# Prompt scan in two alternating half chains, and a store and weight loads placed behind the S5 loads

### Which function is being tuned?

```python
def s5_direction(u, s0, lam_re, lam_im, log_dt, b_re, b_im, c_re, c_im, d, reverse):
    ...
    a = jnp.broadcast_to(lam_bar, bu.shape)
    _, s = lax.associative_scan(_combine, (a, bu), reverse=reverse, axis=1)
    y = jnp.einsum('blgp,ghp->blgh', s, c_mat).real + d.astype(f32).reshape(N_S5_GROUPS, S5_GROUP) * uf
    return y.reshape(bsz, n, D_S5), s[:, last]

def token_mixer(h, s0_f, s0_b, grid_w, lp):
    z = h @ lp['w_in'] + lp['b_in']
    ...
    v = jax.nn.gelu(y_f + y_b)
    v = v * jax.nn.sigmoid(v @ lp['w_glu'] + lp['b_glu'])
    ya = v @ lp['w_proj_a']
    ...
    merged = jax.nn.sigmoid(g_a) * ya + jax.nn.sigmoid(g_b) * yb
    return merged @ lp['w_out'] + lp['b_out'], sf, sb
```

### Which lines change?

The prompts' scan step of 512 elements becomes two of 256, one for groups 0 to 31 and one for groups 32 to 63, each with semaphores of its own. The second runs four chunks behind the first, and their operations alternate. The copies are split in the same way, and Y's groups of the first half wait only for the first chain. On SyncE's queue the store of the kernel matrix goes behind the last S5 loads; on GpSimd's, the first projection weights and one adaLN tile go behind the last four loads of v.

```diff
+P_LAG = 4
@@ sp
+        for gb in range(4, 8):
+            load_z(gb)
         e.wait_ge(w0_in, 1024)
         ld(dr.w0, W0R[:], w0_out)
-        for gb in range(4, 8):
-            load_z(gb)
@@ pool
-        for gb in range(4):
+        for gb in range(8):
             load_v(gb)
         load_to(tile_no["ada", 6] + 1)
-        for gb in range(4, 8):
-            load_v(gb)
@@ pe
         def y(hf, lo, hi):
-            e.wait_ge(*((kept_p, 8) if hf == 0 else (kept_s, 32)))
             if hf == 0:
                 e.wait_ge(w0_in, 1024)
-                e.wait_ge(scan_p, 128)
+            else:
+                e.wait_ge(kept_s, 32)
             for gb in range(lo, hi):
+                if hf == 0 and gb % 4 == 0:
+                    e.wait_ge(kept_p[gb // 4], 8)
@@ act
-        def keep_p(blk):
-            e.wait_ge(scan_p, 4 * (4 * blk + 4))
-            s0 = 4 * blk % 8
-            copy(ZS[:].rearrange("p r (q a) g b -> p r q a g b", q=4)[:, :, :, blk], RP[:, s0:s0 + 4].rearrange("p s r q g -> p r q g s")).then_inc(kept_p, 1)
+        def keep_p(h, blk):
+            e.wait_ge(scan_p[h], 4 * (4 * blk + 4))
+            s0, gs = 4 * blk % 8, slice(32 * h, 32 * h + 32)
+            copy(ZS[:].rearrange("p r (q a) g b -> p r q a g b", q=4)[:, :, :, blk, gs], RP[:, s0:s0 + 4, :, :, gs].rearrange("p s r q g -> p r q g s")).then_inc(kept_p[h], 1)
...
-        keep_p(4)
+        keep_p(0, 4)
+        keep_p(1, 3)
         ua(1, 6)
         ua(1, 7)
-        keep_p(5)
-        keep_p(6)
-        keep_p(7)
+        for blk in range(5, 8):
+            keep_p(0, blk)
+            keep_p(1, blk - 1)
+        keep_p(1, 7)
+        e.wait_ge(kept_p[1], 8)
         y(0)
@@ dve
-        def scan_p_steps(c0, c1):
-            for c in range(c0, c1):
-                cur, nxt = RP[:, c % 8], RP[:, (c + 1) % 8]
...
+        def scan_p_rounds(r0, r1):
+            for r in range(r0, r1):
+                steps = [(h, c, slice(32 * h, 32 * h + 32)) for h, c in ((0, r), (1, r - P_LAG)) if 0 <= c < 32]
+                for h, c, gs in steps:
+                    if c:
+                        e.wait_ge(scan_p[h], 4 * c)
+                    e.tensor_tensor(out=T1P[:, :, :, gs], in0=RP[:, c % 8, :, :, gs], in1=Ab[:, :, :, gs], op=ALU.mult).then_inc(scan_p[h], 1)
+                for h, c, gs in steps:
+                    e.tensor_tensor(out=T2P[:, :, :, gs], in0=RP[:, c % 8, ::-1, :, gs], in1=Bbc[:, :, :, gs], op=ALU.mult).then_inc(scan_p[h], 1)
+                for h, c, gs in steps:
+                    e.wait_ge(scan_p[h], 4 * c + 2)
+                    e.tensor_tensor(out=T2P[:, :, :, gs], in0=T1P[:, :, :, gs], in1=T2P[:, :, :, gs], op=ALU.add).then_inc(scan_p[h], 1)
+                for h, c, gs in steps:
+                    e.wait_ge(scan_p[h], 4 * c + 3)
+                    if c >= 7 and (c + 1) % 4 == 0:
+                        e.wait_ge(kept_p[h], (c + 1 - 8) // 4 + 1)
+                    e.tensor_tensor(out=RP[:, (c + 1) % 8, :, :, gs], in0=T2P[:, :, :, gs], in1=zslot(c, 0)[:, :, :, gs], op=ALU.add).then_inc(scan_p[h], 1)
...
-        scan_p_steps(7, 32)
+        scan_p_rounds(7, 32 + P_LAG)
```

More of the change, by code:

```diff
@@ L428, in build_program @@
     eps_set = sem("eps_set")
-    bn_half, bn_done, sd_done, rs_done, nb_done, ln_done = [{k: sem(n + k) for k in KINDS} for n in ("bn_half_", "bn_done_", "sd_done_", "rs_done_", "nb_done_", "ln_done_")]
-    scan_p, kept_p, scan_s, kept_s = [sem(n) for n in ("scan_p", "kept_p", "scan_s", "kept_s")]
+    bn_half, bn_done, sd_done, rs_done = [{k: sem(n + k) for k in KINDS} for n in ("bn_half_", "bn_done_", "sd_done_", "rs_done_")]
+    nb_done, ln_done = [{k: sem(n + k) for k in ("A", "J2")} for n in ("nb_done_", "ln_done_")]
+    scan_p, kept_p = sems("scan_p", 2), sems("kept_p", 2)
+    scan_s, kept_s = sem("scan_s"), sem("kept_s")
     y_forward = sem("y_forward")
@@ L1367, in act @@
         kern(4)
-        keep_p(0)
+        keep_p(0, 0)
         for q in range(14, 16):
@@ L1373, in act @@
         wy(10)
-        keep_p(1)
+        keep_p(0, 1)
+        keep_p(1, 0)
         wy(11)
@@ L1378, in act @@
         ua(1, 0)
-        keep_p(2)
+        keep_p(0, 2)
+        keep_p(1, 1)
         wy(12)
@@ L1384, in act @@
         kern(6)
-        keep_p(3)
+        keep_p(0, 3)
+        keep_p(1, 2)
         ua(1, 3)
@@ L1723, in dve @@
-        scan_p_steps(0, 1)
+        def scan_p_rounds(r0, r1):
[15 more added lines that the diff above has]
+                    e.tensor_tensor(out=RP[:, (c + 1) % 8, :, :, gs], in0=T2P[:, :, :, gs], in1=zslot(c, 0)[:, :, :, gs], op=ALU.add).then_inc(scan_p[h], 1)
@@ L1724, in dve @@
+        scan_p_rounds(0, 1)
         for q in range(8, 14):
             scales("A", 1, q % 8)
-        scan_p_steps(1, 6)
+        scan_p_rounds(1, 6)
         ln_stats(14)
         ln_stats(15)
-        scan_p_steps(6, 7)
+        scan_p_rounds(6, 7)
         scales("A", 1, 6)
         scales("A", 1, 7)
-        scan_p_steps(7, 32)
+        scan_p_rounds(7, 32 + P_LAG)
         ada2(0)
```

### Where does the old version spend its time?

The page is one execution under the profiler, slowest core; times in us unless marked ns, Lnnn a source line. Parts: engine busy times, 40 slices in busy tenths (PEclk is TensorE's granted clock), DMA queues, the critical chain, the costliest instruction groups (busy, mean ns, idle before and its releaser), DMA issues.

```text
span 1305.8 us, 20544 instructions; the slowest of 8 cores (1288.8 to 1305.8 us)
## 1 busy us (share of the span) xinstructions
PE 1025.1 (79%) x6573; PEld 525.8 (40%) x6666; DVE 769.0 (59%) x1452; ACT 504.5 (39%) x717; POOL 298.1 (23%) x308
## 2 busy tenths in 40 slices
PE   0286627558199999578998988969999699999994
PEld 0254424236154444154443544424444344444441
DVE  7895488832066888976778310547337842361266
ACT  4274568534153321258884101115214474330000
POOL 2464568901001230000004200001053200032000
PEclk9987768769599999789998988979999899999997
DMA  8845658699947777765834475499846418552515
GB/s 207 181 117 133 204 113 208 102 243 238 254 97 153 124 134 178 161 147 96 176 67 113 115 175 157 95 233 215 183 119 120 109 63 190 89 108 66 97 34 96
DMA packets 90730, 186.53 MB, mean 143 GB/s; under 512 B 48320, under 2 KB 54272, under 8 KB 82176
## 3 DMA queue, kind: packets, MB, share of 16 engines
q0 software_dynamic: 15936, 78.42, 35.2%
q1 hardware_dynamic: 58528, 93.20, 25.1%
q10 hardware_dynamic: 16160, 13.57, 3.3%
HBM read 219.29 MB, written 40.08 MB: 199 GB/s over the span
## 4 chain that ended last, share of the span: by engine, by line
PE 41%; DVE 26%; DMA 11%; issue 9%; SPq 7%; ACT 3%; DVEq 1%; ACTq 0%; POOL 0%; another core or an unknown queue 0%; POOLq 0%
PE psum L862 13%; PE psum L1158 12%; SPq L501 7%; PE psum L1147 4%; DVE T1S L1766 3%; DMA s5wP<-u 3%; DMA yout<-xf 2%; DVE T1S L1763 2%; PE psum L1074 2%; DVE RS L1770 2%; DVE psum L1717 2%; DVE T1P L1714 2%; DMA Cm<-cmat 2%; DVE RP L1721 2%; DVE T2S L1764 2%
## 5 line engine op out<-in xcount | busy, mean ns | idle before, releaser
L862 PE MATMUL psum<-h2T,wring 128*128 128x512 bf16 x1003 | 223.5, 383 | 10.4 <-ACT h2T L1196 9.5
L1158 PE MATMUL psum<-wring,hid 128*128 128x512 bf16 x749 | 171.7, 390 | 10.3 <-ACT hid L1416 5.4
L862 PEld LDWEIGHTS psum<-h2T,wring 128*128 128x128 bf16 x1024 | 100.7, 99 | 132.3 <-issue 14.6
L1899 DVE TENSOR_TENSOR rl<-psum,gate 128x512 f32<-128x512 f32 x32 | 22.1, 691 | 166.4 <-PE psum L1158 142.7
L1158 PEld LDWEIGHTS psum<-wring,hid 128*128 128x128 bf16 x768 | 76.2, 100 | 103.5 <-issue 18.9
L1429 ACT ACTIVATE rl<-psum,bias 128x512 f32<-128x512 f32 x128 | 87.1, 683 | 68.9 <-PE psum L862 63.4
L712 POOL DMA_DIRECT2D wring<-w x32 | 17.2, 536 | 358.8 <-PE psum L862 232.4
L862 PE MATMUL psum<-hTP,wring 128*128 128x512 bf16 x372 | 88.7, 391 | 4.6 <-ACT ZS L1178 2.9
L1887 DVE TENSOR_TENSOR hid<-rl 128x512 bf16<-128x512 f32 x48 | 41.8, 883 | 58.6 <-ACT rl L1429 58.6
L1766 DVE TENSOR_TENSOR T1S<-T1S,T2S 128x128 f32<-128x128 f32 x128 | 60.3, 471 | 13.4
L1074 PE MATMUL psum<-vT,wring 128*128 128x512 bf16 x256 | 57.8, 389 | 12.0 <-DMA vT<-v 12.0
(11 more groups left out here) (228 smaller groups left out, 1984.4 us busy)
## 6 DMA issues: line engine op xcount, KB each, us to landing
wring<-w POOLq DMA_DIRECT2D x32, 1024.0 KB, 10.2
wring<-w_ada POOLq DMA_DIRECT2D x12, 1024.0 KB, 15.6
xsl<-xin SPq DMA_DIRECT2D x16, 512.0 KB, 7.4
xj<-xin SPq DMA_DIRECT2D x128, 64.0 KB, 2.5
x1s<-xj SPq DMA_DIRECT2D x16, 512.0 KB, 3.3
xf<-x1s SPq DMA_DIRECT2D x16, 512.0 KB, 8.9
yout<-xf SPq DMA_DIRECT2D x128, 64.0 KB, 10.2
wy<-WYb ACTq DMA_DIRECT2D x16, 256.0 KB, 3.4
```

Of the source, the lines that this page charges most:

```text
L862: t = e.matmul(b[:], lhsT=wv[:, k, cols], rhs=rhs[:, k, ts], start=(k == 0), stop=(k == nk - 1))
L1158: t = e.matmul(b[:], lhsT=hid[:, 8 * ks + k, tb * 128:(tb + 1) * 128], rhs=wv[:, k, :], start=(ks == 0 and k == 0), stop=(ks == 3 and k == 7))
```

### How long did it take before?

| what | value |
|---|---|
| time, median of 3 runs | 1304.32 us (1303.96 to 1305.25) |
| the profiled execution's own time | 1306.82 us |
| its span, slowest core (all cores) | 1305.8 us (1288.8 to 1305.8) |
| TensorE busy | 1025.1 us (79%) |
| VectorE busy | 769.0 us (59%) |
| ScalarE busy | 504.5 us (39%) |
| 160 to 272 us, the scan: VectorE busy | 98.0 of 112 us |
| 276 to 316 us, Y and ub: TensorE busy | 38.9 of 40 us |
| 316 to 340 us: TensorE busy, data moved | 7.3 of 24 us, 223 GB/s |
| 340 to 360 us: TensorE busy, data moved | 6.2 of 20 us, 248 GB/s |
| 367 to 395 us, the prompts' glu: TensorE busy, data moved | 28.0 of 28 us, 129 GB/s |

### What happened to the run time?

Change in run time: -1.4%.

| kernel | median | ratio to before, 95% interval |
|---|---|---|
| before | 1304.11 us | |
| after | 1283.64 us | 0.9858 [0.9836, 0.9880] |

By the ratio the kernel is faster by 1.42%, 18.5 us. The profiled execution of after took 1282.55 us, with a span of 1281.4 us on its slowest core.

What follows compares the result with a forecast made beforehand. The prediction took the prompts' scan as bound by VectorE's dependent operations and the samples' first S5 stage by DMA. It summed 1304.3 + 4.5 (scan) - 22 (loads) + 1 (traffic) = 1288 us, range 1277 to 1301.

Steps and rivals of the forecast that it cites:

- two terms of the sum: Prediction's terms for the prompts' scan, +4.5 us net, and for the samples' S5 loads, -22 us.
- The scan was to cost 4.5 us: Prompts' scan on VectorE: first chain ends 6.3 us later, output matmuls wait 1.8 us less, net +4.5 us.
- The sum of the scan's terms: Prompts' scan: chain 0 takes 102 us instead of 96, +6.3 us; half copy 1.85 us instead of 3.69, -1.8 us.
- The loads were to give 22 us: Samples' first S5 stage: last four groups' 3 MB need about 13 us, land near 335 instead of 357: -22 us.
- The store and the weights were named together: Samples' S5 loads: 2 MB store ahead in their queue and 5.5 MB of weights on the other, both put behind.
- Most of the gain was to stay: After the S5 loads: weights are needed only after 28 us of glu matmuls, so most of the 22 us stays.
- 1 us left for traffic: Later stages: +1 us allowed for traffic that is pushed into them.
- the swap of late arrivals: Rival: late projection weights or v tiles stall TensorE some 20 us, time about 1308 us; chance of slower 0.07.
- a wrong sign: Prompts' scan term, forecast as a net loss of 4.5 us.
- a term that was too large: Samples' S5 loads term, forecast as -22 us.
- one that was too small: Term for traffic pushed into later stages, forecast as +1 us.

### Why the time fell within the range though two terms of the sum were off

The kernel got faster by 18.5 us (ratio 0.9858 [0.9836, 0.9880]), to 1283.64 us. The main cause is two gains: the prompts' scan reaches the output matmuls (Y) 8.4 us earlier, because alternating the two half chains hides the wait of each operation for the one before it, and the stage of the sample's S5 input matmuls is 14.4 us shorter (45.7 to 31.4 us), because its last loads no longer lie behind a 2 MB store and beside the projection weights. The glu stage takes 3.2 us more, Y 1.0 us more and the gap before the glu 0.5 us more, which is a net 18.1 us by the projections, as means over the cores; the rest up to the first w2 matmul takes 308.0 us in both kernels.

- **The scan was to cost 4.5 us; it gave 8.4 us.** This is the step of the prediction that failed, in sign. The prediction took a half operation's estimated duration of 0.42 us as its place in the sequence, and so 8 x 0.42 = 3.36 us for a round. The duration was right (414 to 424 ns), but durations overlap: two independent half operations start 0.33 us apart. It also took the wait for the previous operation as 0.1 us, the gap between shown durations, where the starts show 0.80 us against 0.60 us, thus 0.2 us. Both facts stood in the trace before. A round took 2.65 us, against 2.99 us for a step. With the halves run one after the other, everything else equal, a round took 3.46 us and the kernel 1308.35 us against 1309.83 for the kernel before beside it, ratio 0.9989 [0.9961, 1.0017]; that shows that alternation is the cause. With only the scan changed, the kernel took 1298.41 us against 1308.01 before, ratio 0.9900 [0.9868, 0.9933]. By the Trainium skill, page "Vector Engine (DVE) Microarchitecture Reference", section "Measured stream behaviour on trn2", an operation costs 1.0417 ns per column and about 75 ns after overlap; that makes 342 ns for 256 columns and 608 ns for 512, as an estimate, and the trace agrees with its 0.33 and 0.60 us.
- **The sum of the scan's terms.** The prediction had the first half's chain end 6.3 us later and its last copy 1.8 us shorter. By the starts that chain needs 4 x 1.93 + 28 x 2.65 = 82 us (a round of one half alone takes 1.93 us, as where the second half runs on alone, from 263.50 to 265.43 us) where 32 x 2.99 = 96 us stood, -14 us; 5.5 us come back in waits for ring slots that ScalarE copies late; the half copy took 1.98 us instead of 3.69, -1.7 us, where the prediction had -1.8. That is -10 us against the -8.4 measured; the 1.6 us between are not assigned.
- **The loads were to give 22 us; they gave 14.4.** The mechanism was right, the term's size was not. It let the last loads land 13 us after their issue instead of 36, with all else in the stage as it was. As a mean over the cores the last two take 16.5 us instead of 34.9, so that TensorE's waits for S5 loads fell by 16.8 us (28.4 to 11.6); 2.4 us of the stage lie outside these waits and are only in part assigned. The last load is still issued 10.0 us after the stage's first matmul (9.4 before), since the matmuls must first free its buffer. Two readings under this term were off: the load at 320.77 us was not the last (that went out at 323.77 us), and the weights on the other queue were 2.75 MB, not 5.5. With the queues changed and the scan left alone, the stage took 32.8 us and the kernel 1300.57 us against 1308.01 before, ratio 0.9932 [0.9905, 0.9959].
- **The store and the weights were named together.** They are not equal. With the store put back ahead of the loads the whole gain of the stage was lost (45.4 us), and the kernel took 1300.01 us, ratio 0.9942 [0.9919, 0.9965]. With the weights put back it took 40.0 us, and the kernel 1292.16 us, ratio 0.9884 [0.9832, 0.9936]: the weights' delay of 9.5 us matters only once the store is out of the way. Transfers of one queue slow those of another: with only the weights put back, the last two S5 loads took 27.0 us to land instead of 16.5. By the Trainium skill, page "DMA: Bandwidth & Descriptors", section "Issuing engines are not separate DMA queues", transfers from different engines interleave on the same 16 DMA engines; the 8.6 us that the other queue's weights cost agree.
- **Most of the gain was to stay, with 1 us left for traffic.** Nearly so: no wait of TensorE for weights shows before or in the projections, so that the swap of late arrivals that was named as the strongest way to the other side did not come. But 3.2 us went to something that was not named. The sample's 64 KB start state follows the store in its queue and lands 6.8 us after the first glu matmul, where it landed 4.5 us before it; VectorE waits for it and holds up the glu's gating. With the state put ahead of the store the glu was back at 31.3 us, from 34.3, while the gain in the total (ratio 0.9819 [0.9783, 0.9855]) is not shown. VectorE's wait then ended with the store itself, 6.1 us after the first glu matmul, because the gated v is written over the kernel matrix; the prediction put nothing down for either.
- **The sum.** Forecast +4.5 - 22 + 1 = -16.5 us, measured by stages -8.4 - 14.4 + 1.0 + 3.2 + 0.5 (the gap before the glu) = -18.1 us. The scan came out 12.9 us better than forecast, the loads 7.6 us worse and the rest 3.7 us worse. The time came close to the forecast by luck: a wrong sign was nearly cancelled by a term that was too large and one that was too small.

### What carries over to other kernels?

To cost a chain of short VectorE operations, take start-to-start distances from the timeline, one for an operation that depends on its neighbour and one for an independent one; splitting and alternating pays when the waits removed exceed the extra fixed costs (here 3 waits of 0.2 us against 4 times 0.06 us). When a load is moved ahead in a queue, list what is now later, the moved transfer itself and all behind it, and when each is needed: the smallest load can become the new wait, and so can a store whose buffer is written next. Here the transfer ahead in the same queue set the whole wait, and delaying traffic on another queue gave nothing until that one was gone.

### What was not expected of the hardware?

The profile shows a VectorE operation longer than the slot that it takes: 0.69 us against 0.60 at 512 elements, 0.42 against 0.33 at 256. Waiting for the operation just before costs 0.2 us, and one independent operation between hides it. A 64 KB load took 31.5 us to land behind 2 MB and the S5 loads in its queue, and still 28.2 us on one core (21.4 to 28.4 us over the eight) with only the S5 loads ahead of it in its queue.
